# Two transformer stacks on one core: feed-forward tiles over four PSUM banks, and three smaller reorderings

### Which function is being tuned?

```python
def conv_glu_ffn(x, w_up, conv_w, conv_b, w_down):        # D_FF = 2816
    h = causal_depthwise_conv(x @ w_up, conv_w, conv_b)
    g, u = jnp.split(h, 2, axis=-1)
    return (jax.nn.silu(g) * u) @ w_down

def first_block(...):
    for i in range(DEPTH):                                # 4
        ...                                               # y: the mixer
        x = layer_norm(ALPHA * x + y, ln_g[i, 0], ln_b[i, 0])
        x = layer_norm(ALPHA * x + memory_cross_attention(x, mem_k, mem_v, x_w_q[i], x_w_o[i]), ...)
        x = layer_norm(ALPHA * x + conv_glu_ffn(x, f_w_up[i], ...), ...)

def second_block(...):
    for layer in range(DEPTH_2):                          # 2
        xn = rmsnorm(h, norm_mix[layer])
        mn = rmsnorm(mem, norm_mem[layer])                # the memory norm
        ...                                               # mixer and memory attention
        h = h + merge_heads(heads) @ w_out[layer]
        h = h + conv_ffn(rmsnorm(h, norm_ffn[layer]), ...)
    return rmsnorm(h, norm_final)
```

### What was edited?

- Feed-forward: tiles rotate over four banks (4, 6, 5, 7) instead of two. TensorE computes the first half of tile 2 before it transposes tiles 0 and 1, and the other half after them. The down products of tiles 0 and 1 come together after tile 3; the weights come in the new order.
- The norm of the second stack's memory (in two of the six feed-forwards), and the zeroing of its keys, move from ahead of the tiles to behind tile index 6.
- Cross attention: each group's output is taken three cycles after its scores instead of two, ahead of the exponentials, and the output sums move to the cycles of the latent attention.
- Sliding attention: the keys are turned between the two weight units of v (ScalarE keeps k before v), and the rotation of the second query half is split over two cycles.

```diff
+TILE_BANKS = (4, 6, 5, 7)
+MEMORY_TILE = 6
+def down_tiles(q):
+    return {2: (), 3: (0, 1), FT: (FT - 2, FT - 1)}.get(q, (q - 2,))
...
 def attend(...):
-        if lag == 3 and lag <= c < n + lag:
-            e.output(groups[c - lag])
+        if 3 <= c < n + 3:
+            e.output(groups[c - 3])
         if c < n:
             e.exponentials(groups[c])
-        if lag == 2 and lag <= c < n + lag:
-            e.output(groups[c - lag])
...
-def early_sums(e, c):
-    if c == 3:
-        e.sum_unit(0)
-    elif c == 4:
-        e.sum_unit(1, (0,))
-    elif c == 5:
-        e.sum_unit(1, (1,))
-        e.sum_unit(2, (0,))
-    elif c == 6:
-        e.sum_unit(2, (1,))
-        e.sum_unit(3)
 def sliding(e, j):
...
+        elif c == 2:
+            e.rotate_query_half()
 def cross(e, l):
-        early_sums(e, c)
+        wide_sums(e, c)      # c 4: unit 0; 5: unit 1 (0,); 6: unit 1 (1,), unit 2; 7: unit 3
...
 class Tensor: sliding_start
-        self.project_tokens("v", (6, 7), kw)
+        self.project_tokens("v", (6, 7), kw, part=(0, 1))
         self.turn_tokens("k", half(0), A_KV, (2, 3))
+        self.project_tokens("v", (6, 7), kw, part=(1, 2))
 class Tensor: feed_forward
         self.project_blocks("first", (6, 7), BANK)
-        for q in range(FT):
-            up_tile(q)
-            if q >= 2:
+        up_half(2, 0)
+        for q in range(2):
+            turned_tile(q)
+        up_half(2, 1)
+        for q in range(3, FT):
+            for half in range(2):
+                up_half(q, half)
+            for r in down_tiles(q):
                 unit = self.take(1, D)
-                self.wait_ge("hid", self.tag, q - 2)
+                self.wait_ge("hid", self.tag, r)
...
 class Scalar: sliding_start
         self.turn_tokens("q0", m.qt[:, 0:4, :], 4, (0, 1), SLIDING.scale)
-        self.project_tokens("v", (6, 7), kw, lambda b: m.v[:, b, 0:kw])
         self.wait_ge("vec", self.tag, "zeroed")
         self.turn_tokens("k", lambda i: m.kt[:, i, :], A_KV, (2, 3))
+        self.project_tokens("v", (6, 7), kw, lambda b: m.v[:, b, 0:kw])
 class Scalar, class Vector: feed_forward
-            self.units(3 if q >= 2 else 0)
+            if q >= 2:
+                self.units(2 + len(down_tiles(q)))
             tile(q)
+            if q == MEMORY_TILE and memory is not None:
+                self.second_memory_norm(memory)
 class Vector: query_half, c == 1
-            self.rotated_tokens("q1", (0, 1), BANK, 0)
+            self.rotated_block("q1", 0, BANK, 0, 0)
+    def rotate_query_half(self):
+        self.rotated_block("q1", 1, BANK, 0, 1)
 class Vector: second_memory_norm
+        if l == 0:
+            self.zero_padding(self.m.mem_kt, "mem_zeroed")
```

More of the change, by code:

```diff
@@ L307 @@
     norm_rows = norm_part = norm_scale = add_part = add_scale = norm_finish_last = norm_to_features = nothing
-    next_gains = sums_to = second_memory_norm = zero_memory_keys = second_memory_features = nothing
-    sliding_start = query_half = turn_query_half = keep_query_half = recurrent_block = nothing
+    next_gains = sums_to = second_memory_norm = second_memory_features = nothing
+    sliding_start = query_half = rotate_query_half = turn_query_half = keep_query_half = recurrent_block = nothing
     latent_start = latent_keys = keep_latent_keys = latent_query = keep_latent_query = nothing
@@ L316, with attend @@
     sum_unit = out_finish = feed_forward = fill_last = nothing
-def attend(e, groups, lag, fill, settle):
+def attend(e, groups, fill, settle):
     n = len(groups)
@@ L397, in sliding @@
     e.sliding_start(j)
-    attend(e, groups_of(SLIDING), 3, fill, Engine.nothing)
+    attend(e, groups_of(SLIDING), fill, Engine.nothing)
 def latent(e):
@@ L413, in latent @@
     e.latent_start()
-    attend(e, groups_of(LATENT), 3, fill, settle)
+    attend(e, groups_of(LATENT), fill, settle)
 def cross(e, l):
@@ L433, in cross @@
     e.keep_cross_query(2)
-    attend(e, groups_of(CROSS), 2, fill, settle)
+    attend(e, groups_of(CROSS), fill, settle)
 def forgetting(e):
@@ L447, in forgetting @@
     e.forgetting_start()
-    attend(e, groups_of(FORGETTING, MEMORY), 3, fill, settle)
+    attend(e, groups_of(FORGETTING, MEMORY), fill, settle)
 def dilated(e):
@@ L470, in dilated @@
     e.dilated_start()
-    attend(e, groups_of(DILATED, MEMORY), 3, fill, settle)
+    attend(e, groups_of(DILATED, MEMORY), fill, settle)
 def program(e):
@@ L498, in program @@
         e.stage(f"ffn{l}")
-        if last:
-            e.second_memory_norm(0)
-            e.zero_memory_keys()
         e.norm_rows(l, 2)
-        e.feed_forward(("f", l), 0)
+        e.feed_forward(("f", l), 0, 0 if last else None)
         if last:
@@ L521, in program @@
         e.next_gains()
-        if l < DEPTH_2 - 1:
-            e.second_memory_norm(l + 1)
-        e.feed_forward(("g", l), 1)
+        e.feed_forward(("g", l), 1, l + 1 if l < DEPTH_2 - 1 else None)
         if l < DEPTH_2 - 1:
@@ L668, in memory_queries, with feed_forward @@
         self.features(self.w, 3 * D_MIX, D_MEMQ // P)
-    def feed_forward(self, params, silu_half):
+    def feed_forward(self, params, silu_half, memory):
         name, l = params
@@ L677, in feed_forward @@
             self.unit_in(halves[:, j:j + 2, :, 0:2 * P])
-        for m in range(2, FT + 2):
+        for m in range(2, FT + 1):
             if m < FT:
@@ L682, in feed_forward @@
                     self.unit_in(up[:, :, c:c + P])
-            self.unit_in(down[:, m - 2:m - 1, :])
+            for q in down_tiles(m):
+                self.unit_in(down[:, q:q + 1, :])
     def end(self):
@@ L1203, in norm_to_features, with feed_forward, up_half, turned_tile @@
         self.turn(key)
-    def feed_forward(self, params, silu_half):
+    def feed_forward(self, params, silu_half, memory):
         m = self.m
-        bank = (4, 6)
-        def up_tile(q):
-            k = bank[q % 2]
+        def up_half(q, half):
+            k = TILE_BANKS[q % 4]
+            if half == 0:
+                self.claim(k)
+            self.used(self.feature_out(m.pair(k)[:, half, :], self.take(KT, P)), "made", self.tag, q)
+            self.free[k] = ("conv", self.tag, q)
+        def turned_tile(q):
+            k = TILE_BANKS[q % 4]
             self.claim(k)
             for half in range(2):
-                out = m.pair(k)[:, half, :]
-                if q >= 2:
-                    self.used(self.feature_out(out, self.take(KT, P)), "made", self.tag, q)
-                    continue
                 for b in range(TB):
@@ L1220, in up_tile @@
                     c = (2 * half + q) * P
-                    ins = self.eng.transpose(out[:, b * P:(b + 1) * P], m.n_tok[:, b, c:c + P], m.ident[:])
-                if half == 1:
-                    self.up(ins, "made", self.tag, q)
+                    ins = self.eng.transpose(m.pair(k)[:, half, b * P:(b + 1) * P], m.n_tok[:, b, c:c + P],
+                                             m.ident[:])
+            self.up(ins, "made", self.tag, q)
             self.free[k] = ("conv", self.tag, q)
@@ L1234, in feed_forward @@
         self.project_blocks("first", (6, 7), BANK)
-        for q in range(FT):
-            up_tile(q)
-            if q >= 2:
+        up_half(2, 0)
[6 more added lines that the diff above has]
+            for r in down_tiles(q):
                 unit = self.take(1, D)
-                self.wait_ge("hid", self.tag, q - 2)
+                self.wait_ge("hid", self.tag, r)
                 for b in range(TB):
                     for c in range(2):
-                        if q == 2:
+                        if r == 0:
                             self.claim(b + 2 * c)
-                        ins = down_part(q, unit, b, c, q == 2, False)
-                self.used(ins, "down", self.tag, q - 2)
+                        ins = down_part(r, unit, b, c, r == 0, False)
+                self.used(ins, "down", self.tag, r)
         units = [self.take(1, D) for _ in range(2)]
@@ L1707, in tile @@
             s = q % 2
-            out = [m.pair((4, 6)[s])[:, half, :] for half in range(2)]
+            out = [m.pair(TILE_BANKS[q % 4])[:, half, :] for half in range(2)]
             self.wait_ge("made", self.tag, q)
@@ L1900, in rotated_tokens, with rotated_block @@
     def rotated_tokens(self, what, ks, n, half):
-        m = self.m
+        for b, k in enumerate(ks):
+            self.rotated_block(what, k, n, half, b)
+    def rotated_block(self, what, k, n, half, b):
+        dst = self.m.tok[:, b, half * BANK:half * BANK + n].rearrange("p (h d) -> p h d", d=HD)
         self.wait_ge("made", self.tag, what)
[L1903 to L1906, removed]
+        self.up(self.rope(self.m.psum[:, k, 0:n], n // HD, b, dst), "rotated", self.tag, what, b)
+        self.wait_ge("rotated", self.tag, what, b)
         self.call("rotated", self.made["rotated"], "rotated", self.tag, what)
@@ L2273, in second_memory_norm @@
```

(7 more changed lines are left out.)

### What does the profiler show before the change?

The page is one execution under the profiler, slowest core; times in us unless marked ns, Lnnn a source line. Parts: engine busy times, 40 slices in busy tenths (PEclk is TensorE's granted clock), DMA queues, the critical chain, the costliest instruction groups (busy, mean ns, idle before and its releaser), DMA issues.

```text
span 2239.0 us, 33115 instructions
## 1 busy us (share of the span) xinstructions
PE 2085.5 (93%) x13325; PEld 1876.8 (84%) x13325; DVE 1544.3 (69%) x2678; ACT 1179.8 (53%) x2047; POOL 73.5 (3%) x126
## 2 busy tenths in 40 slices
PE   7999999898999989999998998998987999999998
PEld 7778899787799978889987777997976999877997
DVE  4685777787677686576777767777466766666766
ACT  4454555494455555445545536554454555565554
POOL 3000000010000010000000000001000000000000
PEclk9999999999999999999999999999998999999999
DMA  8424566455366654456543436664524666424663
GB/s 262 151 76 142 181 186 186 134 162 183 119 188 181 185 152 129 135 166 192 181 155 130 145 127 190 187 191 133 157 72 148 187 193 183 160 85 148 183 193 107
DMA packets 412008, 356.17 MB, mean 159 GB/s; under 512 B 16242, under 2 KB 353398, under 8 KB 411856
## 3 DMA queue, kind: packets, MB, share of 16 engines
q1 hardware_dynamic: 405104, 332.49, 49.0%
q0 software_dynamic: 6752, 21.57, 2.9%
HBM read 352.97 MB, written 1.05 MB: 158 GB/s over the span
## 4 chain that ended last, share of the span: by engine, by line
PE 79%; DVE 14%; ACT 4%; DMA 2%; issue 1%; POOL 1%; SPq 0%; DVEq 0%; ACTq 0%
PE psum L720 18%; PE psum L722 18%; PE psum L721 18%; PE psum L1230 15%; DVE w_lo L1820 4%; PE psum L1125 3%; PE psum L1111 1%; DVE small L2176 1%; DVE n_tok L2173 1%; PE psum L814 1%; PE psum L895 1%; PE psum L1054 1%; DMA tok<-in_mem_dram 1%; DVE qt L2247 1%; DVE x_tok L2195 1%
## 5 line engine op out<-in xcount | busy, mean ns | idle before, releaser
L1820 DVE TENSOR_TENSOR w_lo<-w_raw,w_hi 128x1024 fp32r<-128x1024 f32 x639 | 749.5, 1220 | 150.3 <-ACT w_hi L1385 149.6
L720 PE MATMUL psum<-xt_hi,w_hi 128*128 128x256 f32 x2424 | 696.1, 287 | 29.4 <-DVE qt L2247 18.4
L721 PE MATMUL psum<-xt_lo,w_hi 128*128 128x256 f32 x2424 | 693.6, 286 | 0.0
L722 PE MATMUL psum<-xt_hi,w_lo 128*128 128x256 f32 x2424 | 693.3, 286 | 0.0
L1385 ACT CAST w_hi<-w_raw 128x1024 fp32r<-128x1024 f32 x639 | 635.5, 1047 | 70.1 <-DMA w_raw<-in_x_w_q_dram 12.7
L720 PEld LDWEIGHTS psum<-xt_hi,w_hi 128*128 128x128 f32 x2424 | 472.3, 195 | 37.5 <-DVE qt L2247 20.1
L721 PEld LDWEIGHTS psum<-xt_lo,w_hi 128*128 128x128 f32 x2424 | 472.3, 195 | 4.8
L722 PEld LDWEIGHTS psum<-xt_hi,w_lo 128*128 128x128 f32 x2424 | 472.3, 195 | 0.0
L720 PE MATMUL psum<-w_hi,xt_hi 128*128 128x512 f32 (+4 forms) x860 | 328.8, 382 | 24.1 <-DVE xt_lo L1835 17.2
L2247 DVE SCALAR_TENSOR_TENSOR qt<-psum,par,qt 128x255 f32<-128x255 f32 (+1 forms) x528 | 218.1, 476 | 170.0 <-ACT qt L1713 170.0
L722 PE MATMUL psum<-w_hi,xt_lo 128*128 128x512 f32 (+4 forms) x860 | 318.4, 370 | 0.0
(11 more groups left out here) (223 smaller groups left out, 1890.7 us busy)
## 6 DMA issues: line engine op xcount, KB each, us to landing
w_raw<-in_f_w_up_dram SPq DMA_DIRECT2D x160, 512.0 KB, 5.4
w_raw<-in_f_w_down_dram SPq DMA_DIRECT2D x88, 512.0 KB, 3.6
w_raw<-in_w_up_dram SPq DMA_DIRECT2D x80, 512.0 KB, 5.3
w_raw<-in_w_down_dram SPq DMA_DIRECT2D x44, 512.0 KB, 3.6
w_raw<-in_x_w_q_dram SPq DMA_DIRECT2D x32, 512.0 KB, 4.6
w_raw<-in_x_w_o_dram SPq DMA_DIRECT2D x32, 512.0 KB, 4.5
w_raw<-in_a_w_qkv_dram SPq DMA_DIRECT2D x24, 512.0 KB, 4.5
w_raw<-in_w_in_fox_dram SPq DMA_DIRECT2D x20, 512.0 KB, 5.0
```

Of the source, the lines that this page charges most:

```text
L720: self.eng.matmul(out, stat[0], mov[0], start=first, stop=False)
L721: self.eng.matmul(out, stat[0], mov[1], start=False, stop=False)
L722: return self.eng.matmul(out, stat[1], mov[0], start=False, stop=last)
L1820: self.up(self.eng.tensor_tensor(self.m.lo[:, s, :], self.m.raw[:, u % RAW, :], self.m.hi[:, s, :].bitcast(F32), ALU.subtract), "w_lo", u)
```

### What were the times without the change?

| | |
|---|---|
| median of 3 runs | 2240.7 us (2238.72 to 2241.26) |
| profiled execution | 2240.25 us, span 2239.0 us |
| TensorE products, busy | 2085.5 us (93%) |
| VectorE, busy | 1544.3 us (69%) |
| ScalarE, busy | 1179.8 us (53%) |
| chain that ended last | TensorE 79%, VectorE 14%, ScalarE 4%, DMA 2% |

### What was predicted before the run?

The prediction took TensorE to bound the kernel, with only its idle time, about 150 us, to be won. Feed-forward 27 us, sliding 6 and cross nothing net made 33 us off 2240.7: 2208 us, range 2197 to 2223.

### What happened to the run time?

The changed kernel takes 2186.1 us (median of 4, 2183.93 to 2188.39) where the kernel before takes 2241.0 us in the same series.

A forecast was written before the change was run, and what follows sets the result against it.

The forecast's parts named there:

- the feed-forward term: Starts of the six feed-forward stages: of 30.5 us of TensorE's waits, 27 us were expected to go.
- The cross term: Cross stages: two 1.05 us waits each go, 8.4 us in all, but the emptied cycle waits for probabilities; nothing net.
- The sliding term: Two sliding stages: keys ahead of v and the split second rotation give back about 6 of 13.8 us of waits.
- The rival for slower: First down products wait 30.5 us again and each cross stage loses some 3 us: about 2247 us; chance 0.04.

### Why was the prediction wrong: the waits were priced, the clock behind them was not?

The kernel went from 2241.0 to 2186.1 us; 2208 us, with a range of 2197 to 2223, had been forecast. It became faster mainly because TensorE no longer stops at the starts of the six feed-forwards: there 27.5 us of idle time went, and 12.7 us more because the products behind the stops no longer run at the lower clock. The two attention parts gave 8 to 9 us each.

**What held.** TensorE was taken to bound the kernel, and the starts of the six feed-forwards to be where the change acts most. That was right: with the feed-forward part alone the kernel took 2202.4 us, about 40 of the 55 us. Both waits named, 18.4 us for the convolution of tile 0 and 12.1 us for the first block's copies, are absent after, and the idle time of the six stages fell by 27.5 us, where 27 had been forecast. The memory norm found its slack behind tile 6: moved alone it gave 17 us (2224.5 us), and the loop kept its 8.50 us a tile.

**What failed, and the main cause of the miss: the feed-forward term was put at 27 us and measured 40.** The forecast held that only TensorE's idle time could be won: it priced the idle time in the wait list and took the products behind it at their usual rate. In the kernel before TensorE's granted clock fell to its lower level (0.50) after the waits at each feed-forward's start, and part of tile 2's products started every 0.21 us instead of every 0.12. In the fifth feed-forward 24 of them took 5.2 us (1723.64 to 1728.85) where 24 x 0.12 = 2.9 would do. This shows as busy time: TensorE's fell by 16.4 us with the same 13325 products, 12.7 us of it in the six feed-forwards. The test was to leave the order as it was and to fill the waits with products that nobody reads: the kernel became faster, 2231.0 us at a ratio of 0.995 (0.9935 to 0.9965), the granted clock stayed at 1.00 in all six stages, and tile 2's products, read in the first, started every 0.12 us. So 8 to 15 us of the feed-forward's gain are the clock given back, which agrees with the 12.7 us of busy time. The forecast had also left 3.5 us to come back as new waits, and about 4 us did, though for weights and not, as it said, for the hidden tile.

The Trainium skill, on the page "TensorE: Matmul & The Clock Gate", section "What's actually happening", says that the throttled state is the default and that activity releases it, with 1.2 and 2.4 GHz as the two levels. The trace agrees: 0.50 behind the waits, 1.00 once the products had run on.

**The cross term was put at nothing and measured 8 us.** The forecast saw the two waits of 1.05 us per stage go but assumed, with no row for it, that the cycle which loses its sum would wait as long for probabilities. It waits 0.68 us once: ScalarE starts its copy of the turned probabilities as soon as the transposes end, needs 0.59 us for it, and takes up its exponentials only behind it. With the cross part alone the kernel took 2232.1 us, ratio 0.9957, and in the whole change each of the four stages is 2.0 us shorter. Of these, 1.4 us are waits; 0.5 us is a lower busy time with the same 345 products at a granted clock of 1.00 in both, and no run shows its cause.

**The sliding term was put at 6 us and measured 8** (2231.3 us alone, ratio 0.9964). Its idle time fell by 5.4 us, about as forecast; the other 3.4 us are busy time, the same miss as in the feed-forwards: in one stretch of 10 us the granted clock was 0.87 before and 1.00 without the wait of 3.1 us ahead of it. No experiment separated the clock from the rest of this part, so here that cause is argued and not shown.

Together the three terms missed by about 13, 8 and 3 us; less the 1.3 us lost elsewhere, that is the distance from 2208 to 2186 us within 1 us.

**The rival for slower** was that the first down products, two tiles in a row, would wait as long as TensorE had before. They wait 0.5 us, and for a weight rather than for the hidden tile: the up products of tiles 2 and 3 had covered the hidden tiles' chain.

**Order and norm add up where both act.** With the new order but the norm ahead of the tiles the kernel took 2227.8 us. TensorE then waited 7.4 us in the fifth feed-forward (and 12.7 in the fourth, 7.4 of it made by a later load in that experiment) for weights that VectorE split only behind the norm. The new order does not hide the norm, but in the fifth feed-forward it still gave 4.1 us; moving the norm alone gave 9.9, and both together 13.6.

What stays open: no run had four banks with the old order, so what the banks and the order give apart is not shown. The latent attention was 1.8 us longer in the whole change (110.6 against 108.9 us). Its own code is the same in every run, and it took 108.9 us with the norm moved alone and 111.2 us with the filled waits, so a loss of 1.8 us lies within what one trace differs from another.

### What carries over to other kernels?

Price an idle gap of TensorE by its length and by the rate of the products behind it: look at the start-to-start times of the next dozen products and at the granted clock of that stretch, since the wait list shows neither. Work that is needed anyway is the better filling: tile 2's first half ahead of the transposes closed two gaps at once, for some 0.7 us of new waits a stage. And before a norm or another chain is left at the head of a stage, see what else its engine has to deliver there: VectorE's chain of norm and zeroing held up four weight splits, in the middle of the loop the same chain held up nothing.

On banks, the Trainium skill, page "Perfetto Trace Analysis", section "Matmuls", advises that independent groups of products rotate through PSUM banks so that one group's evacuation overlaps the next group's products. The trace agrees where tile 2 had to wait for tile 0's bank (18.4 us before, none after, with the order changed as well); in the steady loop two banks were enough (8.50 us a tile with two and with four).

### What did the runs show of the hardware?

- The clock can fall after TensorE has resumed: in the first feed-forward there were waits of 0.57 us and 2.36 us with transposes between them, then twelve products at about 0.12 us, and only then the half rate, for 3.4 us, among products that look undisturbed. Behind the same two waits in the third feed-forward the half rate came with the first product and held for 25 more (982.2 to 988.1 us).
- Products whose result is thrown away can pay: 4 and 19 of them (18 and 44, 62 and 26 in the two long gaps) in each feed-forward start made the kernel some 11 us faster.
- Shorter gaps did no harm to the clock here: behind the waits of 0.5 us at the first down product the whole start ran at 1.00.
